# A fifth part of the modulation product moved from the merge to the end of the branches, in a two-block fp32 transformer kernel

## The edit

The constant `BESIDE` goes from 4 to 5. It stands in the ring's plan, in the branches of all engines and in the merge of all engines.

```diff
 FIRST = 513 + P
-BESIDE = 4
+BESIDE = 5
 HEADS = (slice(0, 64), slice(64, P))
```

## The computation

```python
c_act = jax.nn.silu(c)
for l in range(DEPTH):                                   # 2 layers
    mod = c_act @ w_mod[l] + b_mod[l]                    # 1024 x 6144
    sh_m, sc_m, g_m, sh_f, sc_f, g_f = jnp.split(mod, 6, axis=-1)
    h = rms_norm(x, norm_mix_g[l]) * (1.0 + sc_m) + sh_m
    x = x + g_m * mixer(h, ...)
    x = x + g_f * moe_ffn(rms_norm(x, norm_ffn_g[l]) * (1.0 + sc_f) + sh_f, ...)
# the mixer: three branches of one projection, then the merge
y_a = diff_attention(qa, ka, va, lam, lambda_init, subln_g) @ w_proj_a
y_b = conformer_conv(ub, ...) @ w_proj_b + b_proj_b
y_c = stick_breaking(qc, kc, vc) @ w_proj_c
g = sigmoid(gates)
merged = g[:, :, 0] * y_a + g[:, :, 1] * y_b + g[:, :, 2] * y_c
return merged @ w_out
# the second block (two layers) has its own modulations, w_mod_2: 1024 x 3072 per layer
shift, scale, gate = jnp.split(silu(c) @ w_mod_2[l] + b_mod_2[l], 3, axis=-1)
```

## Where the time went without the edit

| | |
|---|---|
| median of 3 runs | 2705.87 us (2705.39 to 2708.33) |
| the profiled execution | 2710.71 us, span of its instructions 2709.4 us |
| TensorE busy | 2605.9 us, 96% of the span |
| VectorE, ScalarE, GpSimd busy | 794.1, 532.8, 171.2 us |
| mean granted clock of TensorE | 0.988 of full speed |
| read from HBM | 672.15 MB, 249 GB/s over the span |

### Profiler output for the unedited kernel

The page is one execution under the profiler, slowest core; times in us unless marked ns, Lnnn a source line. Parts: engine busy times, 40 slices in busy tenths (PEclk is TensorE's granted clock), DMA queues, the critical chain, the costliest instruction groups (busy, mean ns, idle before and its releaser), DMA issues.

```text
span 2709.4 us, 29278 instructions
## 1 busy us (share of the span) xinstructions
PE 2605.9 (96%) x11611; PEld 1502.5 (55%) x11611; DVE 794.1 (29%) x2140; ACT 532.8 (20%) x1144; POOL 171.2 (6%) x208
## 2 busy tenths in 40 slices
PE   7998999999999999989999999999999999999998
PEld 4765885343333458658843433333545676664664
DVE  0584123232211216731322322122232222221153
ACT  2225111010000121341100100011221212211153
POOL 3000000010000001010000000000000000001111
PEclk8999999999999999999999999999999999999999
DMA  9777555999999953385589999999205211210400
GB/s 347 255 249 281 205 217 231 410 409 413 413 411 410 406 198 140 125 315 204 206 320 404 403 412 412 405 419 375 72 0 186 63 47 63 78 55 0 171 1 16
DMA packets 210866, 660.35 MB, mean 244 GB/s; under 512 B 18033, under 2 KB 79769, under 8 KB 162976
## 3 DMA queue, kind: packets, MB, share of 16 engines
q1 hardware_dynamic: 196928, 634.32, 60.9%
q0 software_dynamic: 13360, 24.03, 2.5%
q10 hardware_dynamic: 432, 0.01, 0.0%
HBM read 672.15 MB, written 3.52 MB: 249 GB/s over the span
## 4 chain that ended last, share of the span: by engine, by line
PE 85%; DMA 7%; DVE 3%; ACT 2%; issue 1%; SPq 1%; POOL 0%; ACTq 0%; DVEq 0%; POOLq 0%
PE ps L237 39%; PE ps L1788 15%; PE ps L1835 8%; PE ps L1821 8%; DMA ring<-in_w 4%; PE ps L1454 2%; DMA ring<-in_w_mod 2%; PE ps L1769 2%; PE ps L2460 2%; PE ps L562 2%; PE ps L935 1%; PE ps L3047 1%; DMA hx_rows<-hT 1%; DVE ar L1063 1%; PE ps L1803 1%
## 5 line engine op out<-in xcount | busy, mean ns | idle before, releaser
L237 PE MATMUL ps<-hT,ring 128*128 128x256 f32 (+2 forms) x2480 | 639.8, 415 | 3.4 <-ACT xT L1407 3.4
L237 PEld LDWEIGHTS ps<-hT,ring 128*128 128x128 f32 (+1 forms) x2480 | 464.7, 189 | 173.6 <-issue 115.6
L1788 PE MATMUL ps<-ring,ar 128*64 128x512 f32 x1984 | 444.2, 601 | 17.1 <-DMA ring<-in_w 13.5
L1788 PEld LDWEIGHTS ps<-ring,ar 128*64 128x64 f32 x1984 | 149.4, 139 | 304.6 <-issue 303.8
L1835 PE MATMUL ps<-ar 128*128 128x512 f32 x528 | 244.2, 605 | 0.0
L1821 PE MATMUL ps<-ring,ar 128*64 128x512 f32 x576 | 227.3, 602 | 2.1 <-DVE ar L2049 2.1
L1835 PEld LDWEIGHTS ps<-ar 128*128 128x128 f32 x528 | 94.9, 189 | 148.3 <-issue 148.3
L2063 DVE TENSOR_TENSOR ar<-ar,ps 128x256 f32<-128x256 f32 x66 | 27.8, 421 | 463.8 <-ACT ar L1930 457.8
L237 PE MATMUL ps<-ring,hT 128*128 128x256 f32 (+1 forms) x640 | 156.5, 402 | 0.0
L237 PE MATMUL ps<-ring,ar 128*128 128x512 f32 x320 | 140.2, 599 | 5.8 <-ACT ar L2768 2.3
L237 PEld LDWEIGHTS ps<-ring,hT 128*128 128x128 f32 x640 | 120.9, 190 | 40.1 <-issue 26.2
(11 more groups left out here) (417 smaller groups left out, 2550.6 us busy)
## 6 DMA issues: line engine op xcount, KB each, us to landing
ring<-in_w SPq DMA_DIRECT2D x320, 1024.0 KB, 12.5
ring<-in_w_mod SPq DMA_DIRECT2D x36, 2048.0 KB, 12.5
ring<-in_w_in SPq DMA_DIRECT2D x28, 2048.0 KB, 15.3
hT<-in_w SPq DMA_DIRECT2D x29, 1024.0 KB, 12.1
ring<-in_ab_w_in SPq DMA_DIRECT2D x28, 1024.0 KB, 11.9
xT<-in_w SPq DMA_DIRECT2D x27, 1024.0 KB, 13.4
ar<-in_w SPq DMA_DIRECT2D x20, 1024.0 KB, 12.6
ring<-in_w_out SPq DMA_DIRECT2D x4, 2048.0 KB, 10.0
```

The costliest lines, as they stand in the source:

```text
L237: ins = te.matmul(o, l, r, start=(first and i == 0), stop=(last and i == len(pairs) - 1), skip_group_check=lax)
L1788: ins = te.matmul(b[BOTH[u], :], K.x_b[:, kk, BOTH[u]], w[u][:, :, kk, :], start=(kk == 0), stop=(kk == 7))
```

## A guess before measuring

TensorE, busy 96% of the span, was taken as the bound; layer 0 +4.5, layer 1 +6.7 and half clock +1.0 summed to +12.2 us, giving 2718.0 us on the runs' median, range 2710 to 2723.

## Timing with the edit

The edit cost 0.58% of the run time.

The changed kernel takes 2724.95 us (median of 4 runs, 2722.41 to 2727.28) against 2707.1 us of the kernel before (4 runs, 2705.39 to 2708.71): ratio 1.0058, 95% interval 1.0046 to 1.007. On the median that the forecast started from, the ratio gives 2705.87 x 1.0058 = 2721.6 us (2718.3 to 2724.8), 15.7 us more; 12.2 were forecast, with a range of 2710 to 2723. The profiled execution has a span of 2726.0 us against 2709.4, 16.6 us more.

What follows compares the result with a forecast made beforehand.

Steps and rivals of the forecast that it cites:

- What the change removes: Merges: one modulation part, 3.57 us of TensorE, goes from each layer's merge, 7.1 us of gain in all.
- When the weights land: Tail of the branches: layer 0's halves land at 250.85 and 256.49 us, layer 1's at 1181.9 and 1188.1 us.
- the price that the Trainium skill gives: Loads in the tail: at 435 GB/s the second half would land 1.6 us earlier, making the sum +9.0 us.
- Who stands behind: ScalarE in the tail: L1177 waits behind the second half's copy, 8.1 us late in layer 0, 10.3 in layer 1.
- The clock: Tail of the branches: the second half runs at half clock in one of the two layers, +1.0 us, bounds 0 and 2.0.
- The sign for product a: Start of the merge: product a at 271 to 272.5 us in layer 0 and 1207.5 to 1209 us in layer 1.
- Rival 4: Tails and merges: half clock on both halves and both merges' first products, +16.6 us, 2722.5 us; chance 0.09.
- Rival 1: Tail: with weights in time both halves fill TensorE's idle time, the whole 7.1 us gained, 2698.8 us; chance 0.03.
- Rival 3: Tail: more TensorE work keeps it at full clock, -3.3 us, so +7.9 us in all, 2713.8 us; chance 0.12.
- Rival 2: Chain behind L1177: it takes up half of the 18.4 us delay, +3.1 us in all, 2709 us; chance 0.11.
- What costs nothing: Other engines and loads: ScalarE's copies, POOL's read back, late constants, later loads and gate b were taken to add no time.

Runs made afterwards that it cites:

- the small load: The changed kernel with only an eighth of the fifth part's weights loaded, its modulation values left wrong: 2716.13 us, ratio 1.0013 to the kernel before.
- the second trace: The changed kernel traced once more with no further edit: span 2722.9 us, stretches 101.2 and 101.3 us.
- the copy out of the way: The changed kernel with an eighth of the fifth part's weights loaded and ScalarE's copy of the second half five steps later: 2703.51 us, ratio 0.9977.
- the copy later: The changed kernel with ScalarE's copy of the second half five steps later, behind the exponentials, all loads kept: 2711.77 us, ratio 1.0014.
- the better place: The changed kernel's loads, first half behind the last stick-breaking scores, second behind the branches, copies off the chain, VectorE's sum behind the merge: 2705.12 us, ratio 0.9984.

## Review

### Why the prediction came out as it did

**What the change removes** held: 3.57 us per layer were forecast, and the merges have no idle time. From product a to the first gather the mean is 2.9 us shorter in layer 0 and 3.5 in layer 1.

**When the weights land** held to within 0.7 us: 256.56 us (235.35 + 21.21) against 256.49, in a trace that runs 0.6 us early there (first modulation half at 222.07 instead of 222.68 us). The halves took the slots that were read from the earlier trace rows. On the price that the Trainium skill gives (page DMA: Bandwidth & Descriptors, section Specifications): no tail reaches 435 GB/s; they moved 383 and 363 GB/s, and the second half did not come 1.6 us sooner.

**Who stands behind** held in mechanism: L1177 right behind L620 in both layers. Counted from the first modulation half of the branches, L1177 is 8.8 us late in layer 0 (37.1 instead of 28.3 us; forecast 8.1) and 12.3 in layer 1 (38.9 instead of 26.7; forecast 10.3). But the account of it was incomplete. It put the delay down to the landing alone; the small load shows that 4.4 and 5.1 us between part 4's last copy and L1177 come without any late weights, from two halves' matmuls ahead of ScalarE's first step. In the change the landing ended last, so the size of the term did not suffer from this.

**The clock** is the term that was mis-sized most: +1.0 us was taken. In layer 1 the second half took 3.44 us and its copy began 3.50 behind it instead of 1.98: +1.5. The chain from L1177 to product a took 13.3 and 12.9 us instead of 12.4 and 12.3: +0.9 and +0.6, with TensorE at half clock for 6.8 us of it. That is 3.0 us in place of 1.0 (3.8 in the second trace, where both halves ran at half clock); the landings were 0.7 and 0.4 us later than taken. With these the sum is 12.2 + 2.0 + 1.1 = 15.3 us. The spans differ by 16.6; the 1.3 us that are left are less than two traces of one kernel differ by. The sign for product a held in layer 0 (272.44 us, 271 to 272.5 forecast) and not in layer 1: 1215.0 us in place of 1207.5 to 1209, since that layer's branches began 7.8 us late instead of 4.5 to 5.5, and its stretch was 14.5 us longer instead of 10.3. Rival 4, half clock in more places, is nearest to what was seen, though not at the merges' first products, which run at full clock.

The result lies at 2721.6 us on the forecast's scale, near Rival 4's 2722.5. The 0.09 given to that case was too little: the earlier trace rows already had half clock in both tails, behind waits that the change makes longer.

**Rival 1** was priced wrongly. It said that with the weights in time the two halves fill idle time and the whole 7.1 us is gained. The small load gave +0.13%, not -0.26%. The idle time of 3.8 us in the earlier trace rows is four waits of TensorE that all end behind L1177 (1.38, 1.20, 0.56 and 0.66 us); the halves stand ahead of it. With the copy out of the way the gain came (0.9977). **Rival 3** is refuted for the change: the tail had more half clock, not less. With the copy later, two halves more in the tail did go with full clock behind them. The rule of the Trainium skill (page TensorE: Matmul & The Clock Gate, section Why this matters for your kernels) asks to leave TensorE no long idle gaps. The traces agree in direction: the granted clock of the tails is 0.86 in layer 0 of before, 0.85 and 0.81 with the change's waits, and 1.00 in the better place. But the small load, where no half of the fifth part waits, has 0.83 and 0.81, so the wait for its weights is not what decides it. **Rival 2** did not occur: the delay went through in full.

What costs nothing held: POOL issued the fifth row's read back at 264.8 us, VectorE's sums ran from 272.4 us without a wait for it, and nothing at gate b waited.

### What to carry to other kernels

Idle time in a table by stretch has a place in the order: work put ahead of the chain's first step delays all of it, even if the sum of idle time would hold it. When a step is moved, look at each engine's own copy of it (here moving one copy of 0.6 us on ScalarE took back three quarters of the net loss, as much as having the weights in time), and ask what stands right behind it. And a transfer that already comes late says where the next one must not be waited for; move the order of loads and the order of use together, since in a ring each is the other's release.

### What was not expected of the hardware

The same instruction group behind the same wait ran at either clock level: the second half of layer 0, behind a wait of 2.56 us, took 1.92 us in one trace of the changed kernel and 3.21 us in the other:

```profile
256.81 3.21 PE L562 MATMUL ps<-ring,par 128*32 128x512 f32 x16 [2.56 <-DMA ring<-in_w_mod]
```

The stretches of one kernel differ between its two traces by 2.0 and 3.1 us in the kernel before and by 0.8 and 1.8 us in the change; how much of this is the clock was not taken apart.

And a tail of small steps ran at half clock with no wait above 1.4 us right ahead of it (1.38 and 1.20 us before 256.4 us in the earlier trace rows).
